# Casting only w1 and w3 of the experts ahead, and gathering w2 as float32

## The edit

`wc_d` loses its last 2048 columns, and w2 is no longer cast ahead: 64 pieces are left of 96. 40 of them are still issued in the backward stage. The other 24 are issued three a period in forward periods 0 to 7, where it was two a period to period 27. `pool_exload` issues two indirect DMAs in the place of one: w1 and w3 from `wc_d` (8 KB a partition), and w2 from the float32 input `w2p` (8 KB a partition), which the DMA rounds to bf16 (4 KB). Both count on the same semaphore, and `pe_exH` waits for both. They use the same indices, so where nothing is to be loaded neither moves anything.

```diff
--- before.py
+++ after.py
@@ -125,7 +125,7 @@
     C_d = dsc("C_s", [NCH, 128, 256], BF16)
     wz_d = dsc("wz_s", [D, 3072], BF16)
     x1_d = dsc("x1_s", [S, D], F32)
-    wc_d = dsc("wc_s", [32 * 128, 6144], BF16)
+    wc_d = dsc("wc_s", [32 * 128, 4096], BF16)
     h2_d = dsc("h2_s", [S, D], BF16)
     ys_d = dsc("ys_s", [NTL * TSL, D], BF16)
     tok_d = dsc("tok_s", [32 * CAP, 1], F32)
@@ -1134,8 +1134,8 @@
                 dve_edge(e, u + 1)
 
 
-    pieces = [(w13p[n * 128:(n + 1) * 128, i * 2048:(i + 1) * 2048], wc_d[n * 128:(n + 1) * 128, i * 2048:(i + 1) * 2048]) if i < 2 else
-              (w2p[n * 128:(n + 1) * 128, :], wc_d[n * 128:(n + 1) * 128, 4096:6144]) for n in range(32) for i in range(3)]
+    pieces = [(w13p[n * 128:(n + 1) * 128, i * 2048:(i + 1) * 2048], wc_d[n * 128:(n + 1) * 128, i * 2048:(i + 1) * 2048])
+              for n in range(32) for i in range(2)]
     NPB = 40
 
     def pool_root(e, out_, in_, add, w, *keys):
@@ -2001,7 +2001,7 @@
                 pool_ra(e, p - 1, "g", 7, 1, D)
             if 0 < p < NCH:
                 pool_ln(e, p)
-            while npc < min(96, NPB + (96 - NPB) * (p + 1) // 28):
+            while npc < min(64, NPB + 3 * (p + 1)):
                 e.dma_start(out=pieces[npc][1], in_=pieces[npc][0]).then_inc(*d_wcc.up(npc))
                 npc += 1
             if p >= 1:
@@ -2335,8 +2335,9 @@
         t = t_no(i)
         if i >= NSTR:
             e.wait_ge(*p_ex[i - NSTR, "Y"])
-        e.indirect_dma_start(out=wt[i % NSTR][:], out_offset=None, in_=wc_d[:, :], in_offset=IOA(ap=IDXW[:, t:t + 1], axis=0),
-                             bounds_check=breg[1], oob_is_err=False).then_inc(*d_wt[i % NSTR].up(i))
+        for w, lo, hi, key in ((wc_d, 0, 4096, (i, 0)), (w2p, 4096, 6144, (i,))):
+            e.indirect_dma_start(out=wt[i % NSTR][:, lo:hi], out_offset=None, in_=w[:, :], in_offset=IOA(ap=IDXW[:, t:t + 1], axis=0),
+                                 bounds_check=breg[1], oob_is_err=False).then_inc(*d_wt[i % NSTR].up(*key))
 
     def pool_exrows(e, i, breg):
 
@@ -2352,7 +2353,7 @@
     def pool_experts(e, breg):
         forward_done(e)
         e.wait_ge(*v_rt["IDXW"])
-        e.wait_ge(*d_wcc[95])
+        e.wait_ge(*d_wcc[63])
         pool_exload(e, 0, breg)
         for i in range(NAH):
             pool_exrows(e, i, breg)
```

## The computation

```python
def hier_moe(h, w_rg, b_rg, w_re, b_re, w1, w3, w2):
    ...                       # top-1 of 4 groups, then top-2 of its 8 experts
    for e in range(N_EXPERTS):                                    # 32
        a = jax.nn.silu(t @ w1[e]) * (t @ w3[e])                  # (T, 256)
        out = out + comb[:, e:e + 1] * (a @ w2[e])                # (T, 1024)
    return out.reshape(bn, s, d)
...
x = x + gate2 * hier_moe(h, ...)
return rmsnorm(x, final_g)
```

## The kernel as it stood

| | us |
|---|---|
| median of 3 timed runs | 2136.58 (2134.38 to 2144.85) |
| profiled execution, its own time | 2109.03 |
| span of its slowest core (7) | 2107.5 |
| spans of all 8 cores | 2068.4 to 2107.5 |
| TensorE busy | 1580.4 (75%) |
| VectorE busy | 1366.2 (65%) |
| ScalarE busy | 1007.8 (48%) |
| GpSimd busy | 651.9 (31%) |

### Profiler output for the unedited kernel

One profiled execution on the slowest core, in us unless ns is written; L12 is line 12 of the kernel. 1 busy time (PEld: TensorE's weight loads), 2 busy tenths in 40 slices (PEclk: granted clock), 3 DMA queues, 4 the chain that ended last, 5 costly groups with the idle time before them and its releaser, 6 DMA issues.

```text
span 2107.5 us, 34880 instructions; the slowest of 8 cores (2068.4 to 2107.5 us)
## 1 busy us (share of the span) xinstructions
PE 1580.4 (75%) x10115; PEld 802.6 (38%) x10115; DVE 1366.2 (65%) x2017; ACT 1007.8 (48%) x1610; POOL 651.9 (31%) x917
## 2 busy tenths in 40 slices
PE   0748886978987779999999799999617998878000
PEld 0424443434443334444444344444304444444000
DVE  3216686777787577787778577787624654445687
ACT  3425554655655545655655455655413333333222
POOL 2110110110101012223333233432344554543786
PEclk9979999999999989999999999999859999999555
DMA  9896898788863656659999999993058788787798
GB/s 259 173 151 150 201 214 202 208 181 192 201 169 91 235 151 166 162 143 143 155 153 130 142 135 154 175 149 111 36 87 320 233 300 258 232 290 287 231 277 280
DMA packets 185128, 396.43 MB, mean 188 GB/s; under 512 B 75603, under 2 KB 87256, under 8 KB 179570
## 3 DMA queue, kind: packets, MB, share of 16 engines
q1 hardware_dynamic: 138802, 246.06, 42.8%
q0 software_dynamic: 45856, 147.36, 35.2%
q10 hardware_dynamic: 288, 0.79, 0.2%
HBM read 450.03 MB, written 164.93 MB: 292 GB/s over the span
## 4 chain that ended last, share of the span: by engine, by line
PE 46%; DMA 23%; issue 9%; DVE 8%; ACT 6%; SPq 4%; POOL 4%; DVEq 1%; ACTq 0%; POOLq 0%
PE PS L1425 10%; DMA wt<-wc_s,IDXW 8%; PE PS L421 6%; PE PS L1516 5%; PE PS L2204 4%; PE PS L476 4%; SPq L1249 3%; DMA xsc<-xs_s 3%; PE PS L1498 2%; PE PS L2225 2%; DMA cs_s<-csT 2%; DMA x_s<-xr 2%; DMA yg<-ys_s,IDXP 2%; PE PS L525 2%; PE PS L526 2%
## 5 line engine op out<-in xcount | busy, mean ns | idle before, releaser
L1425 PE MATMUL PS<-wz,hTc 128*128 128x512 bf16 x1536 | 364.3, 380 | 0.0
L2204 PE MATMUL PS<-wt,hsT 128*128 128x512 bf16 x760 | 204.8, 394 | 50.2 <-DMA wt<-wc_s,IDXW 50.2
L2253 ACT ACTIVATE hsT<-PS 128x1024 bf16<-128x1024 bf16 x95 | 97.3, 1024 | 266.4 <-PE PS L2191 262.5
L1425 PEld LDWEIGHTS PS<-wz,hTc 128*128 128x128 bf16 x1536 | 147.5, 98 | 166.5 <-issue 2.7
L421 PE MATMUL PS<-hT,winx 128*128 128x512 bf16 x768 | 187.1, 393 | 16.7 <-ACT Ef L716 12.6
L525 PE MATMUL PS<-RR,gT 128*128 128x512 bf16 x256 | 102.6, 401 | 60.9 <-DMA RR<-cs_s 34.3
L1985 POOL TENSOR_SCALAR sm<-sm 128x1 f32<-128x1 f32 (+1 forms) x96 | 23.7, 247 | 402.4 <-ACT junk L1628 186.7
L2338 POOL DMA_INDIRECT wt<-wc_s,IDXW x95 | 94.7, 997 | 152.4 <-PE PS L2225 142.9
L1498 PE MATMUL PS<-wout,yT 128*128 128x512 bf16 x512 | 124.0, 386 | 14.7 <-DVE yT L1707 14.7
L1516 PE MATMUL PS<-wout,yT 128*128 128x512 bf16 x512 | 118.0, 384 | 12.2 <-DVE yT L1707 12.2
L476 PE MATMUL PS<-pre,dgall 128*128 128x512 bf16 x480 | 112.5, 385 | 11.8 <-DVE pre L851 4.9
(11 more groups left out here) (303 smaller groups left out, 3581.7 us busy)
## 6 DMA issues: line engine op xcount, KB each, us to landing
wc_s<-w13p POOLq DMA_DIRECT2D x64, 512.0 KB, 11.4
ys_s<-yst SPq DMA_DIRECT2D x95, 256.0 KB
xin<-x SPq DMA_DIRECT2D x32, 512.0 KB, 11.8
xin<-w_ada SPq DMA_DIRECT2D x32, 512.0 KB, 8.2
wc_s<-w2p POOLq DMA_DIRECT2D x32, 512.0 KB, 11.2
xr<-x SPq DMA_DIRECT2D x32, 512.0 KB, 7.0
x_s<-xr SPq DMA_DIRECT2D x32, 512.0 KB, 13.8
y_s<-yt SPq DMA_DIRECT2D x30, 512.0 KB, 8.2
```

What stands on the lines that cost most here:

```text
L1425: e.matmul(bank(k + n), lhsT=hTc[p % 3][:, kc, :], rhs=wz[:, kc, c0:c0 + 512], start=(kc == 0), stop=False)
L2204: ins = e.matmul(bank(k), lhsT=hsT[i % 3][:, kc, :], rhs=wt[i % NSTR][:, kc * 512:(kc + 1) * 512], start=(kc == 0), stop=(kc == 7))
L2253: e.activation(out=flat(hsT[i % 3]), in_=bank(k).bitcast(BF16), func=AF.Copy).then_inc(*a_ex.up(i, "T"))
```

## Timing with the edit

New time over old: 1.045, so slower.

The changed kernel is slower: the ratio of its time to that of the kernel before is 1.045, 95% interval 1.0355 to 1.0546. On the base of the prediction (2136.6 us) that is 2233 us, from 2212 to 2253; forecast were 2192, with a range of 2156 to 2242. (The plain medians of ten runs each are 2280.9 and 2140.7 us.

The account below looks back on a forecast made before the run. Forward was taken as bound by TensorE, the experts' stage as a race of weight loads against five buffers. On core 7 2107.5 - 18 + 52 + 19 + 2 = 2162.5 us; +55 on 2136.6 gave 2192 us, range 2156 to 2242.

Parts of the forecast that it names:

- Part 1: Forward stage: fewer and earlier casts remove late loads of xs; -18 us on core 7, between 14 and 20 gained.
- rival (d): Forward stage: the gain doesn't come, as the scatters alone make xs late; 2210 us, chance 0.08.
- the cover: First eight forward periods: a third piece raises the DMA share from 0.62 to about 0.76, costed at nothing.
- Part 2: Experts' stage, weight loads: float32 slices add 1.9 us to each of 34 real loads; +52 us, from +35 to +114.
- rival (a): Experts' stage: cast slice as cheap as the plain one, issue hidden in waits; 2121 us, chance 0.06 with near neighbours.
- Part 3: Experts' stage, GpSimd: second gather for 95 tiles makes 3.81 us a tile; +19 us, between nothing and 37.
- rival (b): Experts' stage: only the bytes count, GpSimd's added second lies wholly under waits; 2156 to 2173 us, chance 0.13.
- Rival (c): Experts' stage: queue work of 88 to 114 us and 37 us of issue in full; 2246 to 2272 us, chance 0.10.

Follow-up runs that it names:

- casts_early: Kernel before with 64 of its 96 cast pieces in the backward stage and 32, four a period, in forward periods 0 to 7; ratio 1.0322.
- casts_late: Kernel before with 24 of its 96 cast pieces in the backward stage instead of 40, 72 in forward periods 0 to 27; ratio 1.0206.
- casts_spread: Changed kernel with its 24 forward cast pieces spread over periods 0 to 27; median 2297.9 us of 5 runs, no ratio.
- all_f32: Against the kernel before: no cast ahead, one gather a tile of w1, w3 and w2 in float32, rounded on the way; ratio 1.0416.
- tiny_gather: Kernel before with a second gather of 4 bytes a partition for each tile; fastest of four executions 2224.6 us, beside 2132 to 2159 of before.
- split_bf16: Kernel before with its weights loaded by two bf16 gathers a tile instead of one, all 96 pieces cast as before; ratio 1.0519.
- pool_delay: Kernel before with two GpSimd memsets of about 0.6 us each behind each tile's load, no second gather; ratio 1.009.
- experts_only: Kernel before with two gathers a tile, w2 as float32, but all 96 pieces still cast as before; ratio 1.0646.
- tiny_paced: tiny_gather with two GpSimd memsets of 0.6 us each behind the gathers of each tile; ratio 1.0514 to the kernel before.
- casts_shaped: Kernel before with forward casts three a period in periods 0 to 8, 29 over 9 to 29; median 2170.9 us beside 2187.0, no ratio.

## Looking back

### Why the prediction was right, and where not

| core 7, us | forecast | measured |
|---|---|---|
| backward (first L1744) | 0 | +4.3 |
| forward, 31 steps | -18 | -15.4 |
| lists | 0 | -5.0 |
| experts' stage | +73 | +67.5 |
| combine | 0 | -3.3 |
| span | +55 | +48.0 |

(Measured are differences of the two traces; the last digits don't quite add up.)

**Part 1** held in its size: -15.4 us on core 7 for the -18 forecast, and 34 us on core 4 (745.6 to 711.5) for "some 35", which also ends rival (d). The extra piece per period cost nothing, though the share is 0.99 and not 0.76. The first queue of core 7 from 800 to 940 us in the kernel after answers to the earlier trace rows:

```profile
q0 software_dynamic: 2788, 10.13, 53.4%
```

A piece costs 3.87 us there (53.4% of 140 us for 19.3 pieces), not 3.24, so the cover was thinner than I said; casts_early shows it gone at four. The cause was told half right. Casts and scatters do slow each other, as casts_late shows; but "now the casts end where the scatters begin" wasn't needed, since fewer a period do as well (casts_spread).

**Part 2** was +52. The queue's term is 1.56 us a slice where I took 1.9, just under my lower end of 1.6, and 1.53 in all_f32. The exposed time is the stage's 445 us less tiny_gather's 397, as means of cores 4 to 7: +48. So the queue's work was sized too high (65 us for 53) and its exposed share too low (0.8 for 0.9), and that these two cancel is luck. The float32 slice does cost about what a cast piece costs (1.60 + 1.53 = 3.13 us), which kills rival (a) and with it the idea that a load costs by the bytes that land. A row of weights in two packets costs the first queue 0.46 us a load in split_bf16 on core 6, 15.7 us over 34 loads. The Trainium skill, in "DMA: Bandwidth & Descriptors" ("Queues, rings and completion order"), has the queues take turns packet by packet; the prediction took each row as such a packet and estimated a bound of 26 us from it, and the trace stays below that.

**Part 3** was +19 within 0 to 37, and tiny_gather gives +18.7 on core 7 and +25 as the mean of cores 4 to 7; pool_delay gives +29, so rival (b), in which the issue hides, is out. GpSimd's 3.81 us a tile is 3.78. On cores 4 to 7 the change is the sum that was forecast, 446 us for the stage and 445 measured, twice.

**The step that failed** is in the sum: "Core 5, next to it before, has no reason to gain less in forward, so I keep core 7 as the slowest." I compared the cores by their forward stages alone and gave the second gather two costs, bytes and issue, that I had read on one core. (It left out the clock too, which on core 7 cost the path little.) Cores 0 to 3 have a third one, the late hand-overs, which the sum put at nothing. In the profiled execution their stage was 376 us on average and is 528, 83 more than on cores 4 to 7, and they set the time. The slowest core of die 1 alone would have given 2172.4 - 2107.5 = +65 us; the ratio says +96 (76 to 117), so some 30 us of it are this term, on a die that was ahead by 20 to 39 us before. In the three executions behind the ratio the slowest core of die 0 lies 31 to 57 us above that of die 1, in the profiled one 108. A hint of it was there: "remote" had 10.5 us on core 3 and nothing on core 7. That the range holds the result is luck: its upper end of 2242 was made of queue work and issue on core 7, and the interval reaches to 2253. Rival (c), both terms in full, would have given nearly the measured time for a wrong reason: on no core of die 1 was the stage near its price.

**What stays open** is what makes the hand-overs late, and why mostly on cores 0 to 3. It isn't bytes (tiny_gather, all_f32), not the rounding (split_bf16), not GpSimd's busy time (pool_delay), not the moved casts (split_bf16, experts_only). Gathers in close succession are involved, since tiny_paced has none. In the kernel after, a late hand-over on cores 0 to 3 has beside it (1 us before the transposes to 1.5 behind) a gather that is the fourth to sixth in a row at GpSimd's own pace (medians by core), and the other tiles there have the second, on core 0 the fourth; but cores 4 to 7 go through rows of up to 72 such gathers without one, and core 1 of casts_shaped has 26 with a median of 2. A neighbour's influence on the same die wasn't tried. Nor was that of the recording itself: in every trace cores 0 to 3 have fewer records of semaphore updates than cores 4 to 7 (before 21321 on core 3 and 23962 on core 7, after 20076 and 24954), so something differs between the dies there in every kernel, late hand-overs or not.

### What to carry to other kernels

Splitting one indirect DMA into two can cost more than the bytes it is about: price the instruction on GpSimd, the turn in the queue and the load at its float32 size, and then look at every core and not only at the one that was slowest. Work that is moved ahead has a rate that a stage can carry, and this rate changes with what else is queued there; the stage after the move is read from the trace, not from its average share. Here a load that rounded on the way cost about by the bytes it read, 3.13 us a slice against 1.60, and the kernel without any cast ahead was 4% slower.

### What the runs showed of the hardware

- A gather that rounds float32 to bf16 costs its queue, per 0.524 MB written, 1.53 us more than the bf16 gather's 1.60 us (all_f32); in the changed kernel it is 1.56 us with the second packet of each row.
- An indirect DMA costs GpSimd 0.99 us and 0.27 us behind it, also if it moves 4 bytes a partition or none of its rows. With all 128 indices out of bounds it still gives the queue some 128 packets of 4 bytes (160 a tile with the completions of both gathers).
- Casts from HBM to HBM cost the backward stage 7 to 39 us at 40 pieces and some 85 to 116 us more at 64: forward begins at 766 and 768 us, as means of the cores, with 0 and 24 pieces, at 773 to 805 in the traces with 40, and at 890 with 64.
- On cores 0 to 3 of the changed kernel ScalarE took up TensorE's transposes 2.6 to 14 us after their start, where 0.7 us is the median on cores 4 to 7, in 22 to 32 of 95 tiles; on cores 4 to 7 of the same kernel never. Two other kernels with two gathers a tile, and pool_delay with one, had 1 to 9 such tiles on cores 4 and 5.
